# A decoder step on one Trainium2 core: cached values for one sequence pair loaded from GpSimd's queue, and the order of the key loads around the state stores

## The edit

Three things are changed.

1. Loads 11 and 13 (the second pair of sequences of either group's values) are issued by POOL, behind its stores of the prompt's state. POOL waits by the same `used_up` as SP did: load 11 for the last use of load 7, load 13 for the last use of load 8. Each has a semaphore of its own (`values_full`), which PE waits for.
2. Load 9 is cut in two. Its second sequence goes to the upper half of slot 2 (columns 3072 and up), where no state lies; its four DMAs are issued when `S4` and `norms_done` are there, without waiting for `state_stored`. The four of the first sequence follow once the state is stored.
3. The two router weights are issued behind load 10, and no longer ahead of the wait for `state_stored`. SP then goes on with loads 12, 14 and 15.

```diff
+        values_full = [lasting(f"values_full{i}") for i in range(2)]
...
+        POOL_LOADS = (11, 13)
...
-            per[HOME[n]] += 16 * ndma[n]
+            per[HOME[n]] += 16 * ndma[n] * (n not in POOL_LOADS)
...
                 sp.wait_ge(s.vec_drained, V_AT[("S4", 2)] + 1)
+                keys = loads[9](L, HOME[9])
+                sp.wait_ge(s.norms_done, 1)
+                for dst, src in keys[FAR + 1:]:
+                    sp.dma_start(dst, src).then_inc(slot_full[HOME[9]], 16)
+                sp.wait_ge(state_stored, L * 48 + 48)
+                for dst, src in keys[:FAR + 1]:
+                    sp.dma_start(dst, src).then_inc(slot_full[HOME[9]], 16)
+                stream(L, 10)
                 sp.dma_start(w_route[:, :, 0:NG], ...)
                 sp.dma_start(w_route[:, :, NG:36], ...)
-                sp.wait_ge(state_stored, L * 48 + 48)
-                sp.wait_ge(s.norms_done, 1)
-                for n in range(9, E_AT):
+                for n in (12, 14, 15):
                     stream(L, n)
...
+                for i, (n, m) in enumerate(zip(POOL_LOADS, (7, 8))):
+                    pool.wait_ge(*used_up(s, m))
+                    for dst, src in loads[n](L, HOME[n]):
+                        pool.dma_start(dst, src).then_inc(values_full[i], 16)
                 for i in range(3):
                     pool.wait_ge(rows_stored[i], 16)
...
             def arrived(L, n):
+                if n in POOL_LOADS:
+                    pe.wait_ge(values_full[POOL_LOADS.index(n)], (L + 1) * 16 * ndma[n])
+                    return
```

More of the change, by code:

```diff
@@ L666, in dense_loads, with used_up @@
             sp.sem_inc(aside, 1)
+        def used_up(s, n):
+            if n < 3:
+                return s.act_filled, A_AT[("convS", 3 * n + 2)] + 1
+            if n < 6:
+                return s.act_filled, A_AT[("ABC"[n - 3], NT - 1, 1)] + 1
+            if n < 14:
+                G, m = (n - 6) % 4 // 2, (n - 6) % 2
+                if n < 10:
+                    return s.act_filled, A_AT[("kr", G, 2 * m + 1, 2)] + 1
+                return s.vec_filled, V_AT[("ov", G)] + 1
+            return s.vec_filled, V_AT[("out", n - 14, OUT_ORDER[-1])] + 1
         block = ctx.enter_context(nc.Block())
@@ L678, in _ @@
             sp.dma_start(x[0:NS, NP, :], ins["x_sample"].rearrange("b s d -> (b s) d")).then_inc(x_loaded[NP], 16)
[L680 to L690, removed]
             def room_before(n):
@@ L697, in stream @@
                 for m in room_before(n):
-                    if n != 9:
-                        sp.wait_ge(*used_up(m))
+                    sp.wait_ge(*used_up(s, m))
                 for dst, src in loads[n](L, HOME[n]):
@@ L758, in _ @@
                 down_load(4)
-                sp.wait_ge(*used_up(12))
+                sp.wait_ge(*used_up(s, 12))
                 up_load(0)
@@ L768, in _ @@
                 down_load(2)
-                sp.wait_ge(*used_up(14))
+                sp.wait_ge(*used_up(s, 14))
                 up_load(3)
-                sp.wait_ge(*used_up(15))
+                sp.wait_ge(*used_up(s, 15))
                 up_load(4)
```

## What the kernel has to compute

```python
k_all = jnp.concatenate([kbuf, k_new], axis=1)
v_all = jnp.concatenate([vbuf, v_new], axis=1)
out_b = dilated_attention_blocked(q, k_all, v_all, q_idx)   # (128,1), (512,4), (2048,16)
...
o, s_new = gated_delta(qc, kc, vc, g, beta, s0, chunk)      # the state s_new is an output
...
x = x + jnp.concatenate([out_a, out_b, out_c], axis=-1) @ w_out
x = x + hier_moe(rmsnorm(x, norm2_g), w_group, w_router, w1, w3, w2)
```

## Baseline

| what | value |
|---|---|
| runs (median of 3) | 1746.97 us (1744.42 to 1747.6) |
| profiled execution | 1747.37 us |
| its span | 1745.5 us |
| PE busy | 1509.0 us, 86% |
| DVE busy | 617.7 us, 35% |
| ACT busy | 392.1 us, 22% |
| POOL busy | 148.2 us, 8% |
| queue q1 (DMAs of SP) | 298.98 MB |
| queue q0 (DMAs of POOL) | 25.92 MB |
| queue q10 (DMAs of ACT) | 10.49 MB |

### Its profile

How to read it: one execution, slowest core, us unless ns; L and a number is a source line. 1 busy time by engine, 2 the same in 40 slices (tenths; PEclk the granted TensorE clock), 3 DMA queues, 4 the chain that set the end, 5 groups by cost and what they waited for, 6 DMA issues and landing times. The chain is left out here.

```text
span 1745.5 us, 30179 instructions
## 1 busy us (share of the span) xinstructions
PE 1509.0 (86%) x12862; PEld 964.9 (55%) x12862; DVE 617.7 (35%) x1601; ACT 392.1 (22%) x969; POOL 148.2 (8%) x185
## 2 busy tenths in 40 slices
PE   6999989999789699888489999889997997998782
PEld 3466657777445555444244756677864555554441
DVE  3442237776113311101244422467751232110114
ACT  4212133332411111111231220333333111111112
POOL 0000000000000122222000000000000001222210
PEclk9999899996989699999789998899968997999996
DMA  8141110003892499999801411100149835999995
GB/s 305 50 156 65 64 40 2 2 7 101 309 395 101 184 385 386 393 393 402 301 18 33 167 61 58 40 2 3 20 119 334 343 149 192 390 384 393 392 400 192
DMA packets 107315, 337.35 MB, mean 193 GB/s; under 512 B 33724, under 2 KB 57660, under 8 KB 82476
## 3 DMA queue, kind: packets, MB, share of 16 engines
q1 hardware_dynamic: 85980, 298.98, 45.6%
q0 software_dynamic: 12464, 25.92, 4.3%
q10 hardware_dynamic: 8736, 10.49, 1.7%
HBM read 313.25 MB, written 37.80 MB: 201 GB/s over the span
## 5 line engine op out<-in xcount | busy, mean ns | idle before, releaser
L1437 PE MATMUL bank<-ring,hT_raw 128*128 128x384 f32 (+2 forms) x768 | 228.9, 461 | 0.0
L1437 PEld LDWEIGHTS bank<-ring,hT_raw 128*128 128x128 f32 x768 | 148.8, 195 | 77.9 <-issue 4.5
L2368 DVE TENSOR_TENSOR qkv_raw<-qkv_raw,bank 128x128 f32<-128x128 f32 x64 | 18.5, 288 | 418.8 <-ACT qkv_raw L1104 418.8
L1374 PE MATMUL bank<-hT_raw,ring 128*128 128x512 f32 x288 | 128.5, 599 | 0.0
L840 POOL DMA_INDIRECT proj_raw<-h_rows,idx x64 | 61.1, 955 | 626.4 <-DVE idx L2023 369.1
L1607 PE MATMUL bank<-ring,hT_raw 128*128 128x512 f32 x256 | 113.6, 597 | 0.0
L1700 PE MATMUL bank<-ring,work 128*64 128x256 f32 x640 | 82.7, 413 | 15.6 <-DMA ring<-in_w 13.7
L1374 PEld LDWEIGHTS bank<-hT_raw,ring 128*128 128x128 f32 x288 | 53.6, 191 | 62.1 <-issue 61.1
L1700 PE MATMUL bank<-ring,qkv_raw 128*64 128x256 f32 x576 | 72.4, 404 | 17.3 <-DMA ring<-in_w 17.1
L1104 ACT ACTIVATE qkv_raw<-bank 128x128 f32<-128x128 f32 x64 | 17.8, 278 | 302.0 <-PE bank L1700 302.0
L1689 PEld LDWEIGHTS bank<-consts,proj_raw 64*128 64x128 f32 x512 | 61.3, 201 | 34.0 <-issue 25.1
(11 more groups left out here) (333 smaller groups left out, 2307.3 us busy)
## 6 DMA issues: line engine op xcount, KB each, us to landing
ring<-in_w SPq DMA_DIRECT2D x114, 1024.0 KB, 26.0
proj_raw<-in_w SPq DMA_DIRECT2D x50, 1024.0 KB, 26.8
work<-in_w SPq DMA_DIRECT2D x28, 1024.0 KB, 24.5
ring<-in_w_in SPq DMA_DIRECT2D x10, 1536.0 KB, 18.0
ring<-in_cache_win_k SPq DMA_DIRECT2D x12, 768.0 KB, 5.5
ring<-in_cache_win_v SPq DMA_DIRECT2D x12, 768.0 KB, 8.0
ring<-in_w_out SPq DMA_DIRECT2D x4, 2048.0 KB, 16.1
h_rows<-proj_raw ACTq DMA_DIRECT2D x16, 512.0 KB, 3.6
```

Of the source, the lines that this page charges most:

```text
L1374: mm = pe.matmul(bank[:, 0:SEQ], w[:, k, :], hT[:, k, 0:SEQ], start=k == 0, stop=k == KT - 1)
L1437: mm = pe.matmul(bank[0:ROWS[t], 0:w.shape[2]], hT[:, k, 128 * t:128 * t + ROWS[t]], w[:, k, :], start=k == 0, stop=k == KT - 1)
```

## Timing with the edit

New time over old: 0.9981, so close to no change.

The changed kernel took 1741.9 us (median of 20 runs, 1737.89 to 1746.96), the kernel before 1746.37 us in the same runs (20, 1742.63 to 1748.73). The ratio is 0.9981, with a 95% interval from 0.9974 to 0.9989: 3.3 us faster, between 1.9 and 4.5. The ratio uses all runs; the two medians are 4.5 us apart, the two means 3.4. A second set of runs on another occasion gave 1741.71 against 1745.96 us, a ratio of 0.9979 (0.9969 to 0.9989). The forecast was 1740.5 us, a gain of 6.65 us; direction and range held, the size was half as large again (by the medians) to twice as large (by the ratio) as what came.

The account below looks back on a forecast made before the run. PE, busy 86% of the span, was taken to stand waiting in each layer for loads 9 and 13. Keys 2.1 + 0.35 and values 2 x 2.1 gave 6.65 us, so 1740.5 us; 8 in 10 between 1733 and 1748.

Parts of the forecast that it names:

- The keys: Load 9 in halves: the probabilities' transposes start 2.1 us sooner in the first layer, 0.35 in the second.
- the pessimistic case: State stores: if all of load 9's upper half went ahead of them, they would end 2.0 us later.
- The values: Loads 12 and 13: a second issuer fills the slow eight microseconds, 2.1 us a layer, 4.2 in all.
- issuing alone: Upper bound at the wait of values(1): if only issuing counted, 8 issues fewer on SP, 5.8 us a layer.
- They moved 8 x 0.236 = 1.9 MB: Loads 12 and 13: bytes moved in the slow eight microseconds with SP issuing, at 236 GB/s.
- The 2.7 MB of two issuers: Loads 12 and 13: bytes two full queues move in the slow eight microseconds; 0.8 MB more, 2.1 us.
- Load 11 "no gain, no loss": Load 11 goes out beside load 10 and not behind it; both were in time before, so zero.
- The clock: Start of values(1): PE's first 6 us stay at the lower clock; no gain counted, 3 us at most.
- The sum: Whole kernel: 2.1 + 0.35 + 2 x 2.1 = 6.65 us gained, 1740.5 us forecast.
- The first (issuing was what mattered): Values' loads: issuing was what mattered, and PE's clock comes along; 1734 us, chance 17%.
- The second (q0 is served worse): Load 13 lands later because q0 gets less than q1; 1764 us at quarter rate, 1750.5 at a third; chance 13%.
- The third (nothing comes of the values): Values' loads: POOL's DMAs start late or trickle; 1747.5 us, 1744.5 with half the delay; chance 20%.

Follow-up runs that it names:

- the half near rows: Changed kernel without half of the near rows of loads 12 and 13, same number of DMAs; last keys to values(1) took 13.7 and 14.4 us.
- the keys alone: Kernel before with only load 9 in halves and the router weights moved, all values on SP; 1742.37 us against 1745.96, ratio 0.9978.
- the values alone: Kernel before with only loads 11 and 13 moved to POOL; 1746.61 us against 1745.96, ratio 1.0009.

## Afterwards

### Why the prediction was right, and where it was not

**The keys: right, with its size.** In the profile after, DVE is late next, as worked out: the probabilities' transposes start at 447.49 us (2.2 us sooner; 2.1 was said) and in the second layer 0.4 us sooner relative to the state update (0.35 was said). Over three profiles each, the time to P falls from 25.0 to 23.6 us on average, 1.4 us a layer, against 1.2 in the forecast's mean. By layers it is 1.7 and 1.1 us: that the first profiles gave the 2.1 and 0.35 so exactly is partly luck.

**The state stores: the pessimistic case did not come.** From the first state matmul to the end of SP's wait for the stores it is 11.6 us before and 11.8 after in the second layer. While the stores ran, q1 took 25.9% of the engines for the router weights before and takes 26.5% for the keys after (1295 to 1299.2 us): the one made room for the other. No run moved only one of them.

**The values: mechanism right, size off.** Bytes end the wait (the half near rows), issuing alone would have given 5.8 us and gave nothing like it, and q0 got its share. K to V fell from 19.3 and 19.6 to 17.3 and 17.6 us in the two first profiles, the 2.1 us of the sum. But over three profiles each it is 18.9 before and 17.6 after, 1.3 us a layer. The step that failed in size is "They moved 8 x 0.236 = 1.9 MB": the lowest of six rates of one issuer, whose average is 0.260. The 2.7 MB of two issuers were a little high too: the six places give 8 x 0.327 = 2.6 MB. With both averages the same sum gives (2.6 - 2.1) / 0.39 = 1.3 us, which is what the stages show. So 1.6 us or so of the missing 3 are this term's, in both layers together.

**Load 11 "no gain, no loss": right only together with the other half of the change.** In the changed kernel it costs nothing: the time to P is 23.7 us with load 11 on SP (the keys alone) and 23.7 with it on POOL. The text did not see what it would have cost with load 9 as it was: in the profiles 2.7 us in the first layer and 0.6 in the second, and by the ratios of the two runs (1.0009 against 0.9986) some 4 us in all. A term that was called zero was held at zero by another edit.

**The clock: right where it was spoken of, and not looked at elsewhere.** At the start of `values(1)` PE is at the lower level as before, its first matmuls take 0.85 us. Behind the idle time ahead of P the forecast had nothing. In the first profiles P to K is 14.8 us after and 13.9 before, which takes back 0.9 us of the first layer's 2.2; on average over three profiles it is 0.1 us a layer.

**The sum.** By the averages over three profiles: 2 x (1.4 + 1.3) less 2 x 0.1 for P to K is 5.2 us, against 6.65 forecast and 3.3 (1.9 to 4.5) in the runs. The time to the first expert falls by as much, from 167.3 to 164.7 us a layer, so what is won in the attention does move what follows. Some 0.7 us above the interval of the first set is not accounted for; the second set's interval (up to 5.4) holds it. Six places of a stage that differs by up to 3 us from one execution to the next don't settle more.

**The rivals.** The first (issuing was what mattered) fell: 1.57 of 5.5 MB fewer, in as many DMAs, took 3.4 us off. The second (q0 is served worse) fell: load 13 landed first. The third (nothing comes of the values) is what happened to the values alone, but by another mechanism than POOL being held up: with DVE busy for 3.99 of the eight microseconds, POOL's issues took 0.55 us each as elsewhere, but for one of 1.2 us in the second layer behind 1.4 us of idle time, and load 13 still was done first.

The Trainium skill says in "DMA: Bandwidth & Descriptors", "Issuing engines are not separate DMA queues", that the DMAs of all issuers run on the same 16 engines and interleave. That agrees with the full stretches here, 392 GB/s by one issuer and 399 by two. In these runs order mattered besides: moving a load to another issuer also took it out of the line, and that cost up to 2.7 us at load 9 and 4 us at load 12.

### What to carry to other kernels

Where the DMA engines are full at the end of a wait, look at the stretch before it in which they are not: starting part of the bytes earlier (2.2 us a layer) and waiting in parts (another 3, some of it the clock's) each gave more than a second issuer (1.3). Before a transfer goes to another queue, ask what it stood behind and what stood behind it; both now share the engines with it. And size a term of 2 us from several profiles, not from one.

### What the runs showed of the hardware

Two queues with work on both did not split the bytes evenly. In 20 to 33 us q0 moved 2.82 MB to q1's 2.39, in the larger packets. While loads 12 and 13 were both under way, second layer, 1327.8 to 1339.7 us, it was again q0 with the larger packets that moved more:

```profile
q0 software_dynamic: 577, 2.42, 54.0%
q1 hardware_dynamic: 975, 2.03, 47.3%
```

POOL's load, issued 0.6 us earlier and with the same shapes, was done 3.6 to 3.9 us before SP's. That the size of the packets is the reason is not shown.

A single DMA issue on SP of the router weights, whose rows are 128 bytes, kept SP for 8.33 us behind load 10, with the DMA engines at a share of 0.97 from 446 to 456 us:

```profile
447.92 8.33 SPq L754 DMA_DIRECT2D qkv_raw<-in_w_router  x1
462.30 0.56 SPq L702 DMA_DIRECT2D ring<-in_cache_win_v  x1
```

It cost nothing, since SP's next issue at 462.30 us waited for the last keys. At the place where it stood before it took 0.7 us. Which of the two, the load ahead of it in the queue or the busy engines, holds SP, no run tells.
